# A multiply in place on VectorE, walked in the other order: four tokens outside, 128 expert rows inside

## The chip, the cores and the metric

The kernel runs on one core of one Trainium2 chip. The metric is the device time of one execution in microseconds. The kernel before was run three times, and one execution was profiled.

## What is computed

A stack of three transformer blocks on 256 tokens of width 1024, all in float32. Only the last part of the last block matters here, a mixture of very many tiny experts ("PEER"). Each token picks 8 x 16 experts out of 128 x 128, and for every picked expert a gelu of a dot product is weighted and used as the coefficient of that expert's output row:

```
def block(args):
    xt, it, gt = args
    u = expert_u[it]
    act = jax.nn.gelu(jnp.einsum('td,tkd->tk', xt, u))
    return jnp.einsum('tk,tkd->td', gt * act, expert_v[it])
```

The rest (latent attention, dilated attention, a linear recurrence, cross attention, MLPs) is matmul work that the change does not touch.

## The kernel before

Weights come in 564 units of up to 128 x 1024 float32 through SyncE's DMA queue. For each, ScalarE writes a rounded high part (`wh`, L851) and VectorE the low part (`wl`, L1359), and TensorE multiplies with three products (L346, L347, L348). Five programs, one per engine, are written out in a fixed order and meet at semaphores; nothing is reordered on its engine.

The expert part (`peer` in each program) has four stretches:

1. `eu`: the dot products of all 16384 experts with all 256 tokens, passed through gelu by ScalarE into one tile `C`, 128 partitions x 32768 float32. `C3` names it as (expert row i of 128, token t of 256): for a fixed token, neighbours in i lie 256 elements, 1024 bytes, apart; for a fixed i, neighbours in t lie side by side.
2. The selection: VectorE finds the top experts (hidden beside stretch 1), TensorE transposes the indices and gates into `selT`.
3. The one-hot stretch, which the change touches. For q = 0 to 63, four tokens at a time, two one-hot matrices per token are built in `one` (four buffers): VectorE does three of the second kind in one instruction (128 x 384, L1331) and one of the first kind (128 x 128, L1336; two where q is a multiple of 4), GpSimd one of each kind (L2168, L2169), ScalarE the rest in two steps (`dist`, then `one`, L839). TensorE multiplies the pairs into one PSUM bank, laid out as (token, expert row) with the rows side by side (L339). Then `times(q)` on VectorE multiplies the 4 x 128 numbers of the bank into `C` in place: 512 elements per partition, one instruction. It is written behind the one-hot instructions of q + 1, so VectorE's order is: 128 x 384 for q + 1, 128 x 128 for q + 1, `times(q)`.
4. `ev`: 128 weight units; for each i ScalarE and VectorE split `C3[:, i, :]` into `csh` and `csl`, TensorE accumulates in four banks. It starts with 16 products of `xT` with the identity. The split of the first coefficients waits for `times(63)`.

Helpers: `tt` (L1331) is a VectorE tensor-tensor instruction, `ts` (L1336) a tensor-scalar, `cp` (L1346) a copy, `act` (L839) a ScalarE activation. All have one line each, so rows are told apart by their tiles: `times` is "L1331 C<-psum,C 128x512".

Of the kernel before, what the change touches and what calls it, by code (L numbers as in the profile page):

```python
# [7 lines left out]
ALU = mybir.AluOpType  # L8
# [117 lines left out]
def buffers(nc, ctx):  # L126
# [4 lines left out]
    def sb(name, cols, dt=F32, where=ctx):  # L131
        count[0] += 1
        return where.enter_context(nc.sbuf_tensor(f"{name}_{count[0]}", [128, cols], dt))[:]
# [19 lines left out]
    m = b.mla = Bufs()  # L153
# [30 lines left out]
    for layer in range(2):  # L184
        s = ExitStack()
        m = Bufs()
# [10 lines left out]
    m = b.dil = Bufs()  # L197
# [15 lines left out]
    m = b.mix = Bufs()  # L213
# [38 lines left out]
    m = b.cross = Bufs()  # L252
# [13 lines left out]
    m = b.peer = Bufs()  # L266
    s = ExitStack()
    m.C = sb("C", 128 * 256, where=s)
    m.C3 = m.C.rearrange("p (i t) -> p i t", i=128)
    tail = [m.C[:, (64 + 8 * z) * 256:] for z in range(8)]  # L270
    m.sq, m.skTf, m.tmp = tail[0][:, 0:2048], tail[1][:, 0:2048], tail[4][:, 0:768]
    m.skT = m.skTf.rearrange("p (z n) -> p z n", z=16)
# [27 lines left out]
def cc(b, name, i=0, n=None):  # L300
    a, m = CON[name]
    return b.con[:, a + i:a + i + (m if n is None else n)]

def vc(b, name, i, n=1):
    a, m = VEC[name]
    return b.vec[:, a + i:a + i + n]
# [1006 lines left out]
def vector_program(e, b, S, at):  # L1314
# [4 lines left out]
    def op(i, mark=None):  # L1319
        i.then_inc(S.dve, 1)  # L1320
        n[0] += 1
        if mark:
            at[mark] = n[0]
        return n[0]

    def own():

        ve.wait_ge(S.dve, n[0])

    def tt(o, x, y, f, mark=None):  # L1330
        return op(e.tensor_tensor(o, x, y, f), mark)  # L1331

    def ts(o, x, s1, s2, f0, f1=None, mark=None):
        if f1 is None:
            return op(e.tensor_scalar(o, x, s1, None, f0), mark)
        return op(e.tensor_scalar(o, x, s1, s2, f0, f1), mark)  # L1336

    def stt(o, x, s, y, f0, f1, mark=None):
        return op(e.scalar_tensor_tensor(out=o, in0=x, scalar=s, in1=y, op0=f0, op1=f1), mark)  # L1339
# [5 lines left out]
    def cp(o, x, mark=None):  # L1345
        return op(e.tensor_copy(o, x), mark)  # L1346

    def red(o, x, f, mark=None):
        return op(e.tensor_reduce(o, x, AX.X, f), mark)

    def recip(o, x, mark=None):
        return op(e.reciprocal(o, x), mark)
# [10 lines left out]
    def unit(name, blk):  # L1363
        u = UNIT_OF[name, blk]
        ahead(u)
        return u

    def bank(*name):
        return b.psum[:, at[("bank",) + name], :]

    def phase(name):
        at["phase", "dve", name] = n[0]
        ve.wait_ge(S.pe, at["phase", "pe", name])
        ve.wait_ge(S.act, at["phase", "act", name])
        ve.wait_ge(S.pool, at["phase", "pool", name])
# [67 lines left out]
    def norm_x(tag, gain, shift, dst, sq, tmp):  # L1443
        def low(k):
            z = slice(k * 256, k * 256 + 256)
            if shift is None and k % 2:
                return
            ve.wait_ge(S.act, at[tag, "hi", k])
            if shift is None:
                tt(dst[1][:, z], sq[:, z], dst[0][:, z].bitcast(F32), ALU.subtract, mark=(tag, "lo", k))  # L1450
            else:
                stt(dst[1][:, z], sq[:, z], shift(k), dst[0][:, z].bitcast(F32), ALU.add, ALU.subtract,
                    mark=(tag, "lo", k))

        rsqrt(tag, tmp[:, 256:512], tmp[:, 512:768], tmp[:, 0:256])
        own()
        for k in range(8):
            z = slice(k * 256, k * 256 + 256)
            stt(sq[:, z], b.xT[:, z], gain(k), tmp[:, 0:256], ALU.mult, ALU.mult, mark=(tag, "scaled", k))
            if k:  # L1460
                low(k - 1)
        low(7)
# [521 lines left out]
    def peer():  # L1984
        m = b.peer
        phase("peer")
        norm_x("n6", lambda k: vc(b, "ffn", k), None, m.hh, m.sq, m.tmp)
        for c in range(16):
            unit("w_query_2", c)
        side = topk()  # L1990
        for c in range(128):
            unit("eu", c)
            if c % 2:
                next(side, None)
                if c // 2 == 55:
                    for _ in side:
                        pass
            next(side, None)
        g4 = m.sel[:, 2, :, :].rearrange("p t (h n) -> p (t h) n", h=8)
        gd = m.mr.rearrange("p (h n) -> p h n", n=16)  # L2000
        own()
        tt(gd, g4, g4[:, :, 0:1].broadcast_to([128, 16, 16]), ALU.subtract, mark="gate diff")
        ve.wait_ge(S.act, at["gate exp",])
        red(m.gs[:, 0:16], gd, ALU.add)
        own()
        recip(m.gs[:, 16:32], m.gs[:, 0:16])
        own()
        tt(g4, gd, m.gs[:, 16:32].unsqueeze(2).broadcast_to([128, 16, 16]), ALU.mult, mark="selected")
        for s, k in ((0, 2), (2, 1)):
            ve.wait_ge(S.pe, at["sel", "turned", s])  # L2010
            cp(m.selT[:, s:s + k, :], bank("sel", s)[:, 0:k * 256].rearrange("p (s t) -> p s t", s=k),
               mark=("selT", s))
        own()
        for z in range(2):
            ts(m.minus[z], m.selT[:, 2 * z, :], -1.0, None, ALU.mult, mark="minus")

        def times(q):
            v = m.C3[:, :, 4 * q:4 * q + 4]
            ve.wait_ge(S.pe, at["one", "mm", q])
            ve.wait_ge(S.act, at["eu", "out", 63])  # L2020
            tt(v, bank("one", q).rearrange("p (t i) -> p i t", t=4), v, ALU.mult, mark=("times", q))

        iota = cc(b, "iota")
        for q in range(64):
            o1, o2 = m.one[q % 4][:, 0], m.one[q % 4][:, 1]
            if q >= 4:
                ve.wait_ge(S.pe, at["one", "mm", q - 4])
            tt(o2[:, 0:3], iota.unsqueeze(1).broadcast_to([128, 3, 128]),
               m.selT[:, 1, 4 * q:4 * q + 3].unsqueeze(2).broadcast_to([128, 3, 128]), ALU.is_equal)
            for i in (0, 3) if q % 4 == 0 else (0,):  # L2030
                t = 4 * q + i
                ts(o1[:, i, :], iota, m.selT[:, 0, t:t + 1], m.selT[:, 2, t:t + 1], ALU.is_equal, ALU.mult,
                   mark=("one", "dve", q))
            if q:
                times(q - 1)
        times(63)

        def coef_low(i):
            ve.wait_ge(S.act, at["coef hi", i])
            tt(m.cs[i % 4][1], m.C3[:, i, :], m.cs[i % 4][0].bitcast(F32), ALU.subtract, mark=("coef", i))  # L2040

        for i in range(128):
            unit("ev", i)
            for k in range(2 if i == 0 else 0):
                coef_low(k)
            if i + 2 < 128:
                coef_low(i + 2)
        xt = m.C[:, 0:2048].rearrange("p (t n) -> p t n", t=2)
        ve.wait_ge(S.act, at["final square",])
        tt(m.fs[:, 4:6], m.fs[:, 0:4:2], m.fs[:, 1:4:2], ALU.add, mark="final sum")  # L2050
        ve.wait_ge(S.act, at["final sqrt",])
        recip(m.gs[:, 2:4], m.gs[:, 0:2])
        own()
        ve.wait_ge(S.norm_final, 16)
        for t in range(2):
            for h in range(2):
                z = slice(h * 512, h * 512 + 512)
                stt(xt[:, t, z], bank("acc", t, h), m.gs[:, 2 + t:3 + t], m.nf[:, z], ALU.mult, ALU.mult,
                    mark=("final", t))
# [170 lines left out]
def program(nc, d, out):  # L2230
    ctx = ExitStack()
    b, S, at = buffers(nc, ctx), semaphores(nc, ctx), Marks()
    idle = Tally()
    tensor_program(idle, b, S, at)
# [199 lines left out]
```

## Time and profile before

| | |
|---|---|
| median of three runs | 2235.43 us (2235.26 to 2236.53) |
| the profiled execution | 2235.26 us, of which the span is 2233.2 us |
| TensorE busy | 2035.8 us (91%) |
| VectorE busy | 1459.5 us (65%) |
| ScalarE busy | 1089.2 us (49%) |
| GpSimd busy | 172.2 us (8%) |

A share of the span is a mean over stretches with different limits. The 2.1 us between the span and the time lie before and after what the profile records.

### The profile page before, as it was taken

Reading aid. Unit: us, or ns where it says so; the run is one execution under the profiler, and the core shown is the slowest. Engines: PE = TensorE matmul, PEld = TensorE weight load, DVE = VectorE, ACT = ScalarE, POOL = GpSimd, SP = SyncE. Lnnn points to the kernel's source line nnn. Section 1 sums busy time; section 2 is a strip of 40 time slices with the busy share of each in tenths; the row PEclk is TensorE's granted clock in tenths of the full one; section 3 lists DMA queues with packets and bytes.
Section 4 is the critical chain, followed back from the end, with each engine's and each line's share of the span. In section 5 each row is a group of like instructions: output and inputs, shape, how many; then the busy total and the mean of one; then the engine's idle time right before and its main releaser. Section 6 shows DMA issues by size and latency. Waiting matters only on the chain.

```text
span 2233.2 us, 34387 instructions
## 1 busy us (share of the span) xinstructions
PE 2035.8 (91%) x14140; PEld 1873.7 (84%) x14140; DVE 1459.5 (65%) x2577; ACT 1089.2 (49%) x1676; POOL 172.2 (8%) x243
## 2 busy tenths in 40 slices
PE   2768999899999998998978889999999879999998
PEld 2646999789998978998858889999999767888886
DVE  6696885666766556744755444888886696555554
ACT  3544553335664145543654444444444695444444
POOL 3020000000000000000000000000000393000000
PEclk7879999889999699999899999999999999999999
DMA  6534687425554014665413434555555303555553
GB/s 261 195 118 147 209 282 250 157 95 201 205 170 147 10 52 157 189 189 165 175 66 123 146 122 158 171 189 184 185 188 183 112 1 113 189 188 189 188 189 122
DMA packets 97083, 356.20 MB, mean 160 GB/s; under 512 B 10704, under 2 KB 10832, under 8 KB 96544
## 3 DMA queue, kind: packets, MB, share of 16 engines
q1 hardware_dynamic: 83824, 305.04, 40.7%
q0 software_dynamic: 12672, 48.08, 6.9%
q8 instruction: 111, 1.82, 0.3%
q10 hardware_dynamic: 432, 0.90, 0.1%
q14 instruction: 44, 0.36, 0.1%
HBM read 352.93 MB, written 1.05 MB: 159 GB/s over the span
## 4 chain that ended last, share of the span: by engine, by line
PE 79%; DVE 15%; ACT 4%; DMA 1%; issue 1%; SPq 0%; POOL 0%; DVEq 0%; ACTq 0%
PE psum L346 23%; PE psum L347 22%; PE psum L348 22%; PE psum L339 10%; DVE C L1331 2%; PE psum L353 1%; DVE wl L1359 1%; DVE araw L1342 1%; DVE one L1331 1%; ACT work L839 1%; DVE one L1336 1%; DVE work L1339 1%; DMA first<-in_ada_w 1%; DVE first L1342 0%; ACT sqh L839 0%
## 5 line engine op out<-in xcount | busy, mean ns | idle before, releaser
L1359 DVE TENSOR_TENSOR wl<-raw,wh 128x1024 fp32r<-128x1024 f32 (+1 forms) x564 | 686.5, 1222 | 466.2 <-ACT wh L851 465.2
L851 ACT ACTIVATE wh<-raw 128x1024 fp32r<-128x1024 f32 (+1 forms) x564 | 592.7, 1052 | 466.0 <-PE psum L348 466.0
L346 PE MATMUL psum<-peer_hh,wh 128*128 128x256 f32 x1152 | 325.4, 282 | 4.1 <-DVE peer_hl L1331 4.0
L347 PE MATMUL psum<-peer_hl,wh 128*128 128x256 f32 x1152 | 324.5, 282 | 0.0
L348 PE MATMUL psum<-peer_hh,wl 128*128 128x256 f32 x1152 | 324.4, 282 | 0.0
L346 PEld LDWEIGHTS psum<-peer_hh,wh 128*128 128x128 f32 x1152 | 217.8, 189 | 5.4 <-DVE peer_hl L1331 4.4
L347 PEld LDWEIGHTS psum<-peer_hl,wh 128*128 128x128 f32 x1152 | 218.1, 189 | 0.0
L348 PEld LDWEIGHTS psum<-peer_hh,wl 128*128 128x128 f32 x1152 | 218.0, 189 | 0.0
L346 PE MATMUL psum<-wh,csh 128*128 128x512 f32 x512 | 202.3, 395 | 0.0
L347 PE MATMUL psum<-wl,csh 128*128 128x512 f32 x512 | 202.2, 395 | 0.0
L348 PE MATMUL psum<-wh,csl 128*128 128x512 f32 x512 | 202.2, 395 | 0.0
L346 PE MATMUL psum<-mlp_hh,wh 128*128 128x256 f32 x512 | 148.1, 289 | 8.3 <-DVE mlp_hl L1339 8.3
L347 PE MATMUL psum<-mlp_hl,wh 128*128 128x256 f32 x512 | 145.9, 285 | 0.0
L348 PE MATMUL psum<-mlp_hh,wl 128*128 128x256 f32 x512 | 145.8, 285 | 0.0
L347 PE MATMUL psum<-h1l,wh 128*128 128x256 f32 x512 | 144.1, 281 | 0.0
L346 PE MATMUL psum<-h1h,wh 128*128 128x256 f32 x512 | 144.1, 281 | 0.0
L348 PE MATMUL psum<-h1h,wl 128*128 128x256 f32 x512 | 144.1, 281 | 0.0
L346 PE MATMUL psum<-dil_hh,wh 128*128 128x256 f32 x448 | 137.9, 308 | 6.0 <-DVE dil_hl L1339 4.1
L347 PE MATMUL psum<-dil_hl,wh 128*128 128x256 f32 x448 | 130.2, 291 | 0.0
L348 PE MATMUL psum<-dil_hh,wl 128*128 128x256 f32 x448 | 130.2, 291 | 0.0
L346 PEld LDWEIGHTS psum<-wh,csh 128*128 128x128 f32 x512 | 96.0, 187 | 23.5
L348 PEld LDWEIGHTS psum<-wh,csl 128*128 128x128 f32 x512 | 96.0, 187 | 23.5
(412 smaller groups left out, 4603.4 us busy)
## 6 DMA issues: line engine op xcount, KB each, us to landing
raw<-in_mlp_w SPq DMA_DIRECT2D x128, 512.0 KB, 4.1
raw<-in_eu SPq DMA_DIRECT2D x128, 512.0 KB, 3.3
raw<-in_ev SPq DMA_DIRECT2D x128, 512.0 KB, 3.2
araw<-in_ada_w POOLq DMA_DIRECT2D x80, 512.0 KB, 4.2
raw<-in_dil_qk SPq DMA_DIRECT2D x48, 512.0 KB, 3.7
raw<-in_dil_v SPq DMA_DIRECT2D x24, 512.0 KB, 4.2
first<-in_ada_w SPq DMA_DIRECT2D x8, 1024.0 KB, 18.2
raw<-in_w_in SPq DMA_DIRECT2D x16, 512.0 KB, 3.3
```

What stands on the lines that cost most here:

```text
L339: i = e.matmul(o, l, r, start=start, stop=stop, skip_group_check=loose)
L346: e.matmul(o, l[0], r[0], start=start, stop=False, skip_group_check=loose)
L347: e.matmul(o, l[0], r[1], start=False, stop=False, skip_group_check=loose)
L348: i = e.matmul(o, l[1], r[0], start=False, stop=stop, skip_group_check=loose)
L353: t = e.transpose(o, i, ident)
L839: e.activation(o, i, f, **kw).then_inc(S.act, 1)
L851: e.activation(b.wh[v % NSPLIT][:, 0:cols], b.raw[v % NRAW][:, 0:cols], ACT.Copy).then_inc(S.hi, 1)
L1331: return op(e.tensor_tensor(o, x, y, f), mark)
L1336: return op(e.tensor_scalar(o, x, s1, s2, f0, f1), mark)
L1339: return op(e.scalar_tensor_tensor(out=o, in0=x, scalar=s, in1=y, op0=f0, op1=f1), mark)
L1342: return op(e.tensor_tensor_reduce(out=o, in0=x, in1=y, scale=1.0, scalar=init, op0=f0, op1=f1, accum_out=acc), mark)
L1359: e.tensor_tensor(b.wl[v % NSPLIT][:, 0:cols], b.raw[v % NRAW][:, 0:cols], b.wh[v % NSPLIT][:, 0:cols].bitcast(F32), ALU.subtract).then_in ...
```

## The change

`times` walks the same 512 elements in another order. Before, its inner dimension was the four tokens and its outer one the 128 rows; now the inner one is the 128 rows and the outer one the four tokens. The tile `C`, its layout, every other reader and writer, and the multiplication itself stay as they are; a second name for `C` with its dimensions swapped is added.

```
     m.C3 = m.C.rearrange("p (i t) -> p i t", i=128)
+    m.Ct = m.C.rearrange("p (i t) -> p t i", i=128)
...
         def times(q):
-            v = m.C3[:, :, 4 * q:4 * q + 4]
+            v = m.Ct[:, 4 * q:4 * q + 4, :]
             ve.wait_ge(S.pe, at["one", "mm", q])
             ve.wait_ge(S.act, at["eu", "out", 63])
-            tt(v, bank("one", q).rearrange("p (t i) -> p i t", t=4), v, ALU.mult, mark=("times", q))
+            tt(v, bank("one", q).rearrange("p (t i) -> p t i", t=4), v, ALU.mult, mark=("times", q))
```

## Rows read from the trace of the kernel before

**Rows 1.** The page: the chain that ended last, shares of the span by engine and line.

```profile
PE 79%; DVE 15%; ACT 4%; DMA 1%; issue 1%; SPq 0%; POOL 0%; DVEq 0%; ACTq 0%
PE psum L346 23%; PE psum L347 22%; PE psum L348 22%; PE psum L339 10%; DVE C L1331 2%; PE psum L353 1%; DVE wl L1359 1%; DVE araw L1342 1%; DVE one L1331 1%; ACT work L839 1%; DVE one L1336 1%; DVE work L1339 1%; DMA first<-in_ada_w 1%; DVE first L1342 0%; ACT sqh L839 0%
```

**Rows 2.** Busy time by stretch: eu's end, the gap, the one-hot stretch, ev.

```profile
core 0: us, PE busy (x) PEld busy (x) DVE busy (x) ACT busy (x) POOL busy (x), PEclk, DMA share, GB/s
1700.00:1760.00 60.00, 60.00 (x510) 60.00 (x509) 27.63 (x25) 27.12 (x31) 0.00 (x0) 1.00 0.55 184
1772.00:1859.00 87.00, 68.38 (x486) 58.69 (x487) 87.00 (x197) 83.51 (x212) 87.00 (x121) 1.00 0.00 1
1870.00:2223.00 353.00, 352.68 (x1512) 283.00 (x1510) 193.50 (x248) 169.65 (x249) 0.00 (x0) 1.00 0.54 180
```

**Rows 3.** The chain between 1799 and 1806 us: start, us, what.

```profile
by line: DVE C L1331 42.8%; DVE one L1331 33.3%; DVE one L1336 25.9%
...
1800.58 0.60 DVE C L1331
1801.18 0.47 DVE one L1331
1801.64 0.31 DVE one L1336
```

**Rows 4.** Groups by form, 1771.7 to 1859.5 us: count, busy and mean ns, idle before.

```profile
L839 ACT ACTIVATE one<-dist,selT,eq 128x128 f32<-128x128 f32 x106 | 52.3, 493 | 3.5
L2169 POOL TENSOR_SCALAR one<-con,selT 128x128 f32<-128x128 f32 x61 | 48.6, 796 | 0.0
L1331 DVE TENSOR_TENSOR C<-psum,C 128x512 f32<-128x512 f32 x62 | 42.0, 678 | 0.1
...
L1331 DVE TENSOR_TENSOR one<-con,selT 128x384 f32<-128x384 f32 x61 | 33.1, 542 | 0.0
L1336 DVE TENSOR_SCALAR one<-con,selT 128x128 f32<-128x128 f32 x76 | 27.3, 375 | 0.0
```

**Rows 5.** Timeline of ScalarE, 1800 us: two pairs of steps.

```profile
1800.18 0.39 ACT L839 ACTIVATE dist<-con,cand 128x128 f32<-128x128 f32 x1
1800.60 0.49 ACT L839 ACTIVATE one<-dist,selT,eq 128x128 f32<-128x128 f32 x1
1801.00 0.39 ACT L839 ACTIVATE dist<-con,cand 128x128 f32<-128x128 f32 x1
```

**Rows 6.** Timeline of the end of the one-hot stretch.

```profile
1859.44 0.69 DVE L1331 TENSOR_TENSOR C<-psum,C 128x512 f32<-128x512 f32 x1
...
1860.56 3.74 PE L339 MATMUL psum<-con,xT 128*128 128x128 f32 x32
1860.76 0.69 DVE L1331 TENSOR_TENSOR C<-psum,C 128x512 f32<-128x512 f32 x1 [0.63 <-PE psum L339]
1861.37 1.22 DVE L1359 TENSOR_TENSOR wl<-raw,wh 128x1024 fp32r<-128x1024 f32 x1
...
1862.50 1.09 DVE L1331 TENSOR_TENSOR csl<-C,csh 128x256 fp32r<-128x256 f32 x3
...
1864.06 0.48 PE L346 MATMUL psum<-wh,csh 128*128 128x512 f32 x1
```

**Rows 7.** VectorE's groups by form, whole span: two-input and one-input instructions.

```profile
L1359 DVE TENSOR_TENSOR wl<-raw,wh 128x1024 fp32r<-128x1024 f32 x556 | 679.1, 1227 | 461.4 <-ACT wh L851 460.5
L1331 DVE TENSOR_TENSOR csl<-C,csh 128x256 fp32r<-128x256 f32 x128 | 53.3, 418 | 0.0
...
L1331 DVE TENSOR_TENSOR na<-xT,ntmp 128x1024 f32<-128x1024 f32 x2 | 6.5, 3300 | 0.0
...
L1331 DVE TENSOR_TENSOR mla_hl<-psum,mla_hh 128x512 fp32r<-128x512 f32 x4 | 2.8, 692 | 5.5 <-ACT mla_hh L839 5.5
...
L1335 DVE TENSOR_SCALAR cross_work<-cross_work,cst 128x256 f32<-128x256 f32 x8 | 2.5, 350 | 0.1
...
L1335 DVE TENSOR_SCALAR memx<-memx,sm 128x1024 f32<-128x1024 f32 x2 | 1.4, 745 | 0.0
```

**Rows 8.** The copies of line 1346: ns min/median/max, first and last start.

```profile
L1346 DVE COPY xT<-mlp_sq x8: 376/380/382, 1048.5 to 1054.2; 128x256 f32<-128x256 f32 x8
L1346 DVE COPY k_tok<-kr x2: 419/422/426, 99.0 to 99.3; 128x512 f32<-128x512 f32 x2
```

**Rows 9.** TensorE's clock: two windows of low clock, and the first products.

```profile
750.00:760.00 10.00, 10.00 (x49) 10.00 (x48) 4.18 (x8) 0.00 (x0) 0.00 (x0) 0.50 0.01 2
...
1765.00:1770.00 5.00, 2.17 (x11) 2.04 (x10) 3.34 (x9) 3.31 (x9) 3.90 (x6) 0.52 0.00 0
...
1767.99 5.03 PE L339 MATMUL psum<-one 128*128 128x128 f32 x24 [2.83 <-POOL one L2169]
```

## The prediction, as it was put on record

> **What bounds the kernel now.** I read the page's chain first. Four fifths of it are TensorE; of the rest, `times` (the row "DVE C L1331") holds 2%, an unusual share for an instruction that runs 64 times [rows 1]. So I asked for the stretches around it. In `eu` and `ev` TensorE is busy all the time and VectorE half of it; in the one-hot stretch it is the other way round: VectorE is busy 87.00 of 87.00 us, GpSimd too, ScalarE 83.51, TensorE 68.38 [rows 2]. Then the chain inside the stretch: it runs through VectorE and nothing else, 0.60 us for `times`, 0.47 for the wide one-hot, 0.31 for the narrow one, again and again [rows 3]. VectorE's groups show 0.1 us of idle time in all before 62 `times` [rows 4]. The reader is to see that nothing else can hide a nanosecond added to `times` there. One round takes 0.60 + 0.47 + 0.31 = 1.38 us, and every fourth has a second narrow one, so 1.44 us on average.
>
> How much could a faster `times` give? ScalarE makes seven pairs of steps in four rounds, and a pair takes 0.82 us from start to start (1800.18 to 1801.00) [rows 5]; 7 x 0.82 / 4 = 1.435 us a round. ScalarE is as full as VectorE. A gain on VectorE alone would stop there, at next to nothing; a loss is paid in full.
>
> **The change, part by part.** Nothing is added or removed: the same 64 instructions of 512 elements, the same waits, the same tile. Only two access patterns change, and each has its own price.
>
> The PSUM side: before, neighbours were 128 elements (512 bytes) apart, now they are side by side. The row of a two-input instruction of the same size that reads PSUM densely takes 692 ns [rows 7]; `times`, with its jumps, takes 678 [rows 4]. So the jumps in PSUM cost nothing before, and making them dense gives nothing: 0, with 0 as both bounds.
>
> The `C` side, read and written: before, four neighbours of 16 bytes in all, then a jump of 1024 bytes; now every element is a jump of 1024 bytes, for the read and for the write. What does dense cost? Two-input instructions take 418 ns for 256 elements and 1227 for 1024 [rows 7], that is 1.05 ns an element and 149 ns fixed. 149 + 512 x 1.05 = 688: `times` at 678 runs at the dense rate. Groups of four are free.
>
> No two-input row has an inner jump in SBUF, so the price has to be bounded.
> - Below: 0. The engine asks for one element per 1.05 ns, and that may be slow enough for any address.
> - The nearest row: the copy `xT<-mlp_sq` reads its source in jumps of 256 and 64 bytes, never two neighbours together (it undoes a permutation of tokens), and writes densely. It takes 380 ns for 256 elements [rows 8]. What would a dense one take? One-input instructions between SBUF tiles move an element in (745 - 350) / 768 = 0.51 ns [rows 7], two at a time; the copy of 512 elements in runs of 32 takes 422 [rows 8], so a dense one of 256 would take 422 - 256 x 0.51 = 290. The jumps cost 90 ns. Spread over 128 pairs, each a step with a jump, that is 0.70 ns a step; spread over single elements 0.35.
> - Above: the slowest rows of a two-input instruction of any length are the two of `na<-xT,ntmp`, 3300 ns for 1024 elements [rows 7], beside GpSimd and the DMAs of the start. (3300 - 1227) / 1024 = 2.02 ns an element more.
>
> I take 0.70 ns: `times` makes one step per element, each with one jump on its read port, which is the copy's step. 512 x 0.70 = 0.36 us more per `times`, so about 1.04 us instead of 0.68. The low bound is 0, the high bound 512 x 2.02 = 1.03 us.
>
> How many of the 64 are on the path? `times(62)` and `times(63)` come after VectorE's last one-hot. Behind them TensorE has its own work: 32 records of products with the identity, 3.74 us from 1860.56, and `ev` starts at 1864.06, while VectorE was through with the first of its three low parts some 0.4 us after 1862.50 [rows 6]. VectorE has about 1.1 us to spare there. `times(63)` waited 0.63 us for TensorE, so `times(62)` grows into that wait, and `times(63)` grows by 0.36 into the 1.1. Both are hidden; if TensorE's identity products were not there, they would add 0.36. That leaves 62 on the path, the first ones too, because VectorE had been busy nearly without a break since `times(0)`.
>
> Sum: 62 x 0.36 = 22.3 us. The profiled execution took 2235.26 us, a span of 2233.2 and 2.1 around it; the median of the runs is 2235.43, 0.17 more. 2235.4 + 22.3 = 2257.7, say 2258.
>
> What is late next? Each `times` frees a PSUM bank, but there are eight and TensorE uses one a round. TensorE, ScalarE and GpSimd fill four buffers of `one` and then wait for TensorE's products of four rounds ago, so they go idle for 0.36 us a round and nobody waits for them. The weights of `ev` were fetched before. `C`'s layout is the same, so `csh` and `csl` cost what they did.
>
> **The clock.** With a round of 1.80 us TensorE issues 8 records in it where it had 1.44. The clock stood at 1.00 all through the stretch [rows 2], and at 0.50 between 750 and 760 us, where TensorE had 49 short records in 10 us without an idle gap on the page [rows 9]; the new rate is 8 / 1.80 x 10 = 44. So a fall from 2.4 to 1.2 GHz can't be excluded. At 0.52 the first 24 records took 5.03 us [rows 9], 1.68 for a round's eight, still under 1.80: it would not bind in the stretch. But the identity products would take up to 3.7 us more, and the first products of `ev` something until the clock is back. I put that at 5 us if it comes, one chance in four, and leave it out of the likeliest sum.
>
> **The rivals.**
> - *Not slower: the jumps are free.* VectorE would keep its one element per 1.05 ns for any address, as it does with jumps of 512 bytes in PSUM. For it: that very PSUM side, and that a two-input instruction asks for half as much per port as a copy that moves pairs. Against it: the copy's 90 ns. It decides the sign from a price under 0.07 us per `times` (4.5 us / 62), a duration of up to 750 ns. Time 2235.4. The Trainium skill, "VectorE: DVE Perf Modes", section "Mode 1× (REGULAR) — the baseline", speaks for this one: the mode of one result per cycle makes no assumptions, and strides and PSUM operands all work in it; by that rule alone the time stays 2235.4.
> - *The write pays as the read does.* The copy wrote densely, so nothing of its 90 ns is for writes. If the write's jump costs another 0.70 ns, one behind the other: 62 x 0.72 = 44.6 us, 2280. If it costs more, up to the high bound: 62 x 1.03 = 64 us, 2299, or a little beyond.
> - *The weak form*: 0.35 ns an element, 512 x 0.35 x 62 = 11 us, 2246.
> - *Faster*: only if the dense PSUM read is worth something after all. The row of 692 ns speaks against it, and ScalarE's 1.435 us a round caps it at a fraction of a microsecond.
>
> **How the numbers follow.** What a measurement of this kernel can tell from no change is about 0.2%, 4.5 us. Likeliest, a price near one jump's (from 0.5 ns an element to a second full step of 1.05): 0.50, with its own range of 2250 to 2274, the clock's 5 us taken in. Write pays too: 0.18. Weak form: 0.09. Free: 0.20. Faster: 0.03. So slower 0.77, same 0.20, faster 0.03. The range has to reach down to the free case (without it more than 2 in 10 would be out) and up to most of the write's case: 2234 to 2302, the high bound of 2299 and half of the clock's 5 us.
>
> **What would show it.** Right: `times` between 0.95 and 1.25 us in the group of 62, the chain still VectorE alone, the stretch longer by 62 times the growth, `eu` and `ev` as they were, ScalarE and GpSimd idle in every round. Wrong in the size: another duration of `times`, and I would then look at which side, read or write, makes it. Wrong in the mechanism: `times` at 0.68 (free), or a growth that the stretch does not show (a slack I missed), or TensorE's clock at 0.5 at the stretch's end and a late start of `ev`.

## The result, and the profile after

The changed kernel took 2269.76 us (median of four runs, 2269.29 to 2275.85), the kernel before 2235.35 (four runs). The ratio is 1.0172, with a 95% interval of 1.0155 to 1.019: 35 to 42 us slower, against the 22 that the prediction put at the likeliest. A second series of five runs gave 2270.61 and a ratio of 1.0163 (1.0147 to 1.018).

The profiled execution took 2275.26 us, with a span of 2273.5, so it is one of the longer ones. Its windows by stretch, columns as in [rows 2]:

```profile
1772.00:1900.00 128.00, 86.23 (x493) 75.49 (x494) 126.27 (x200) 83.96 (x212) 91.20 (x121) 0.84 0.00 1
1912.00:2223.00 311.00, 311.00 (x1335) 249.78 (x1334) 173.35 (x223) 151.63 (x222) 0.00 (x0) 1.00 0.57 188
```

`eu` and `ev` are as full as they were [rows 2]: TensorE is busy in all of 1700 to 1760 us and in all 311 us of the second line. What was an 87 us stretch is now 128, VectorE is busy in 126.27 of it, ScalarE in 84 and GpSimd in 91: two engines that were full now wait. Column seven is new: TensorE's granted clock, 1.00 before, is 0.84 on average. The groups of the stretch, against [rows 4]:

```profile
L1332 DVE TENSOR_TENSOR C<-psum,C 128x512 f32<-128x512 f32 x63 | 81.8, 1298 | 3.4 <-PE psum L340 3.3
...
L840 ACT ACTIVATE one<-dist,selT,eq 128x128 f32<-128x128 f32 x107 | 52.8, 494 | 38.8 <-PE psum L340 36.5
...
L2170 POOL TENSOR_SCALAR one<-con,selT 128x128 f32<-128x128 f32 x61 | 48.9, 802 | 0.0
L2169 POOL TENSOR_SCALAR one<-con,selT 128x128 f32<-128x128 f32 x61 | 44.6, 731 | 30.5 <-PE psum L340 30.3
...
L1332 DVE TENSOR_TENSOR one<-con,selT 128x384 f32<-128x384 f32 x62 | 34.1, 550 | 0.0
```

(The lines are one further down than before, since the change added one: GpSimd's L2170 is the L2169 of [rows 4]. In some of the experiments below they are two further down or more.) `times` went from 678 to 1298 ns, the wide one-hot beside it hardly moved, from 542 to 550. The timeline of VectorE shows the new round, 2.00 us from one `times` to the next where it was 1.38:

```profile
1778.39 1.31 DVE L1332 TENSOR_TENSOR C<-psum,C 128x512 f32<-128x512 f32 x1
1779.61 0.55 DVE L1332 TENSOR_TENSOR one<-con,selT 128x384 f32<-128x384 f32 x1
1780.08 0.39 DVE L1337 TENSOR_SCALAR one<-con,selT 128x128 f32<-128x128 f32 x1
1780.39 1.29 DVE L1332 TENSOR_TENSOR C<-psum,C 128x512 f32<-128x512 f32 x1
```

From start to start a `times` now holds 1.21 to 1.22 us (1778.39 to 1779.61) where it held 0.60 [rows 3], 0.61 to 0.62 more. 62 x 0.61 = 37.8 us: that is the change's whole cost within its interval. This execution can be added up more closely. The way from the start of `times(0)` to the first product of `ev` was 93.99 us before and is now 134.28, 40.3 us longer. Of these, 62 multiplies make 37.8; VectorE waited seven times for TensorE between two `times`, 1.6 us in all, where it had not waited before; and TensorE's eight records of the last round took 2.04 us at a granted clock of 0.50, so that its products with the identity began 0.9 us later behind `times(62)` (2.04 us after its start, before 1.12).

The end of the stretch, to be held against [rows 6]:

```profile
1898.73 1.31 DVE L1332 TENSOR_TENSOR C<-psum,C 128x512 f32<-128x512 f32 x1
...
1900.77 3.80 PE L340 MATMUL psum<-con,xT 128*128 128x128 f32 x32
1901.02 1.31 DVE L1332 TENSOR_TENSOR C<-psum,C 128x512 f32<-128x512 f32 x1 [0.98 <-PE psum L340]
...
1904.33 0.48 PE L347 MATMUL psum<-wh,csh 128*128 128x512 f32 x1
```

The first product of `ev` comes 3.56 us after the identity products began, and came 3.50 after them before: the last two multiplies cost nothing themselves, as the prediction had it.

### The profile page after: what moved, and what is told of

Its sections match the earlier page's. It is cut to its first block, busy times and chain, and to the rows that moved or that the text cites. A ratio compares the mean times of both kernels' runs of the same rounds, so it can differ in the third digit from the quotient of the medians.

```text
span 2273.5 us, 34387 instructions
## 1 busy us (share of the span) xinstructions
PE 2050.6 (90%) x14140; PEld 1886.1 (83%) x14140; DVE 1499.0 (66%) x2577; ACT 1089.3 (48%) x1676; POOL 176.3 (8%) x243
## 3 DMA queue, kind: packets, MB, share of 16 engines
q1 hardware_dynamic: 83824, 305.04, 40.3%
HBM read 352.93 MB, written 1.05 MB: 156 GB/s over the span
## 4 chain that ended last, share of the span: by engine, by line
PE 81%; DVE 10%; ACT 6%; issue 2%; DMA 1%; SPq 0%; DVEq 0%; ACTq 0%; POOL 0%
PE psum L347 22%; PE psum L348 22%; PE psum L349 22%; PE psum L340 13%; PE psum L354 1%; ACT one L840 1%; DVE wl L1360 1%; DVE araw L1343 1%; ACT work L840 1%; DVE work L1340 1%; DMA first<-in_ada_w 1%; ACT dist L840 1%; DVE first L1343 0%; ACT sqh L840 0%; DMA araw<-in_ada_w 0%
## 5 line engine op out<-in xcount | busy, mean ns | idle before, releaser
L340 PE MATMUL psum<-one 128*128 128x128 f32 x512 | 90.8, 335 | 44.9 <-ACT one L840 23.3
L340 PEld LDWEIGHTS psum<-one 128*128 128x128 f32 x512 | 79.6, 238 | 56.2 <-ACT one L840 27.5
```

What stands on the lines that cost most here:

```text
L340: i = e.matmul(o, l, r, start=start, stop=stop, skip_group_check=loose)
```

## Experiments: where the 1298 ns come from

The question was which side of the access makes the cost, and whether anything else than its length costs time. Four kernels hold eight kinds of multiply each, by q mod 8, so that one profile shows eight samples of every kind beside the same neighbours. The edits are abridged here: a number in front of an instruction is the value of q mod 8 for which it runs.

**Read and write apart.** `s3` is 512 columns of scratch, `toks` is the changed view of `C`, `rows` the old one.

```diff
+            own()                      # waits for the VectorE instruction before
+            0: tt(rows, ps_jump, rows)         1: tt(rows, ps "(i t) -> i t", rows)
+            2: tt(toks, ps "(i t) -> t i", toks)   3: tt(toks, ps_dense, toks)
+            4: tt(two, ps_dense, two)          # two tokens, 128 rows, two tokens
+            5: tt(s_dense, ps_dense, toks)     6: tt(toks, ps_dense, s_dense)
+            7: tt(s_dense, ps_dense, s_dense)
```

> The multiply's pattern changes with q mod 8, so that one profile holds eight of each; every multiply first waits for the VectorE instruction before it. From 4 on, the coefficients written are not the reference's. 0: as before, groups of four rows in C, jumps in PSUM. 1: the same in C, PSUM dense. 2: jumps in C, jumps of 16 bytes in PSUM. 3: as changed. 4: two tokens side by side, then a jump. 5: reads C with jumps, writes a dense scratch. 6: reads the scratch densely, writes C with jumps. 7: scratch to scratch, dense. Known: 0 takes 678 ns, 3 takes 1298. Theory (the prediction's step, corrected in size): the read's jump alone makes the cost: 1 and 7 at 680 to 692, 2 at 1298, 5 at 1298, 6 at 690. Rival 1, read and write each pay 0.6 ns an element: 5 and 6 at about 990 each. Rival 2, only reading and writing the same place with jumps is dear: 5 and 6 both below 750. Rival 3, the write alone: 5 at 690, 6 at 1298. Pattern 4: 680 if two hits on a 16-byte line are enough, about 990 if each change of line costs.

The timeline of VectorE in it, from a kind 2 to the next kind 1 (the line of kind 2 comes first):

```profile
1786.98 1.30 DVE L1333 TENSOR_TENSOR C<-psum,C 128x512 f32<-128x512 f32 x1
...
1789.42 1.30 DVE L1333 TENSOR_TENSOR C<-psum,C 128x512 f32<-128x512 f32 x1
...
1791.60 0.72 DVE L1333 TENSOR_TENSOR C<-psum,C 128x512 f32<-128x512 f32 x1
...
1793.15 1.05 DVE L1333 TENSOR_TENSOR sel<-psum,C 128x512 f32<-128x512 f32 x1
...
1795.08 1.06 DVE L1333 TENSOR_TENSOR C<-psum,sel 128x512 f32<-128x512 f32 x1
...
1797.19 0.69 DVE L1333 TENSOR_TENSOR sel<-psum,sel 128x512 f32<-128x512 f32 x1
...
1798.82 0.69 DVE L1333 TENSOR_TENSOR C<-psum,C 128x512 f32<-128x512 f32 x1 [0.21 <-PE psum L341]
...
1800.79 0.69 DVE L1333 TENSOR_TENSOR C<-psum,C 128x512 f32<-128x512 f32 x1 [0.56 <-PE psum L341]
```

All eight samples of a kind agree within 0.04 us. The read alone costs 0.36 us, the write alone 0.37, both together 0.62: a little less than their sum. That is rival 1 of this experiment, at 1.05 us where it said 0.99; the theory on record with it, that the read makes all of it, fell. The PSUM side is nothing in either order, 16-byte jumps included.

**Two hits on a line.** All 64 multiplies as kind 4.

```diff
-            v = m.Ct[:, 4 * q:4 * q + 4, :]
+            v = m.Ct[:, 4 * q:4 * q + 4, :].rearrange("p (u v) i -> p u i v", u=2)
...
-            tt(v, bank("one", q).rearrange("p (t i) -> p t i", t=4), v, ...)
+            tt(v, bank("one", q).rearrange("p (u v i) -> p u i v", u=2, v=2), v, ...)
```

> All 64 multiplies walk C two tokens side by side, then 128 rows, then the other two tokens: half the jumps of the change. If two hits on a line are enough (the rule on lines of 16 bytes): 678 ns a multiply, 2235, same as before. If each change of line costs what it costs in the change, 1.2 ns: 256 jumps, 678 + 256 x 1.2 less the 128 free ones, about 830 to 990 ns, 2245 to 2254.

Measured: 2234.74 us, ratio 1.0005 (0.9993 to 1.0017), no difference from before. A multiply took 715 ns, 0.04 us above the old one, which 62 times would be 2.3 us, less than this comparison can tell. Half of the change's jumps cost a sixteenth of its price, so it isn't the jumps that are counted, but whether a jump is followed by a neighbour.

**How large a step.**

```diff
+            own()
+            n_ = (1, 2, 3, 4, 8, 16, 32, 64)[q % 8]
+            v = m.C[:, 0:512 * n_].rearrange("p (k n) -> p k n", n=n_)[:, :, (q // 8) % n_]
+            tt(v, bank("one", q), v, ALU.mult)
```

> In place on C with one constant step between neighbours, PSUM dense; the step goes with q mod 8: 4, 8, 12, 16, 32, 64, 128, 256 bytes. Every multiply first waits for the one before it on VectorE; the coefficients are not the reference's. Theory, lines of 16 bytes: 4 and 8 bytes at 680 to 692 ns (two hits or more), 12 bytes in between (some lines hit once), 16 bytes and more all at about 1298, whatever the step. Rival, it is the size of the jump (a bank that comes back at some power of two): 16 to 64 bytes cheaper than 256, growing with the step. Rival 2, any step above 4 bytes costs: 8 bytes already above 1000.

One set in the timeline of VectorE, steps of 4, 8, 12, 16, 32, 128 and 256 bytes (at 64 bytes it took 1.07 us):

```profile
1785.21 0.69 DVE L1333 TENSOR_TENSOR C<-psum,C 128x512 f32<-128x512 f32 x1
...
1787.28 0.69 DVE L1333 TENSOR_TENSOR C<-psum,C 128x512 f32<-128x512 f32 x1 [0.65 <-PE psum L341]
...
1788.90 0.89 DVE L1333 TENSOR_TENSOR C<-psum,C 128x512 f32<-128x512 f32 x1 [0.20 <-PE psum L341]
...
1790.86 1.11 DVE L1333 TENSOR_TENSOR C<-psum,C 128x512 f32<-128x512 f32 x1
...
1792.89 1.09 DVE L1333 TENSOR_TENSOR C<-psum,C 128x512 f32<-128x512 f32 x1
...
1796.80 1.16 DVE L1333 TENSOR_TENSOR C<-psum,C 128x512 f32<-128x512 f32 x1
...
1799.09 1.30 DVE L1333 TENSOR_TENSOR C<-psum,C 128x512 f32<-128x512 f32 x1
```

Both the theory and its first rival hold a part. Up to 8 bytes nothing, at 12 bytes (lines of 16 hit once or twice) a third of the full price, from 16 bytes on 0.4 us; and then a second rise, over 128 bytes (0.47) to 256 bytes, where it is the 0.61 of the change.

**One side at a time, by step; and the other factor from SBUF.**

```diff
+            own()
+            0..2: tt(s3, ps, step(4, 16, 64))   3..5: tt(step(4, 16, 64), ps, s3)
+            6: tt(step(4), ps, step(64))        7: tt(toks, s_dense, toks)
```

> One side at a time, and the size of the step. By q mod 8; each multiply waits for the VectorE instruction before it, and the coefficients are not the reference's. 0, 1, 2: read from C in steps of 16, 64, 256 bytes, write dense. 3, 4, 5: read dense, write in steps of 16, 64, 256 bytes. 6: read in steps of 256, write in steps of 16. 7: in place with jumps of 1024, but the other factor from SBUF instead of PSUM. Known: one side at 1024 bytes 1.05 us, both 1.31, both at 16 to 64 bytes 1.09, dense 0.69. Theory A: a side costs 0.36 us for any step of 16 bytes or more, and two sides meet each other more seldom when the step is small: 0 to 5 all at 1.05, 6 at 1.1 to 1.3. Theory B: the copy in steps of 64 and 256 bytes shows that small steps are cheaper by themselves (0.35 ns a line instead of 0.7): 0 and 3 at 0.87, 2 and 5 at 1.05, 6 at 1.2. For 7: 1.31 if the other factor's place is nothing to it, more if the two reads share what the jumps need.

```profile
1769.27 1.08 DVE L1333 TENSOR_TENSOR sel<-psum,C 128x512 f32<-128x512 f32 x1 [1.69 <-PE psum L341]
...
1773.05 1.05 DVE L1333 TENSOR_TENSOR sel<-psum,C 128x512 f32<-128x512 f32 x1
1775.36 1.10 DVE L1333 TENSOR_TENSOR C<-psum,sel 128x512 f32<-128x512 f32 x1
...
1779.20 1.07 DVE L1333 TENSOR_TENSOR C<-psum,sel 128x512 f32<-128x512 f32 x1
1781.01 1.13 DVE L1333 TENSOR_TENSOR C<-psum,C 128x512 f32<-128x512 f32 x1
...
1799.67 1.38 DVE L1333 TENSOR_TENSOR C<-sel,C 128x512 f32<-128x512 f32 x1
```

The lines are the kinds 0, 2, 3, 5, 6 and 7; the steps of 64 bytes, kinds 1 and 4, took 1.02 to 1.04 us in all their samples. One side alone costs 0.34 to 0.41 us for any step from 16 bytes up. That is theory A. So the second rise in the run before is not a dearer read or a dearer write: it is what the two do to each other, 0.4 us for both in small steps (hardly more than one side), 0.61 in large ones. Kind 7 took 1.38 in six of its eight samples and 1.32 in two; why is not shown.

**Copies, another place, straddled lines.**

```diff
+            own()
+            0: cp(s3, C dense)   1: cp(s_dense, toks)   2: cp(toks, s_dense)
+            3: cp of 256, source "p (r s l) -> p l s r", as in mlp
+            4: tt(toks 128 tokens away, ps_dense, toks)
+            5: pairs of tokens (4q+3, 4q+4), (4q+7, 4q+8)
+            6: tt(m.C3[:, :, 4q+2:4q+6], ps_jump, the same)   7: as before
```

> Eight kinds by q mod 8, each waiting for the VectorE instruction before it; the coefficients are not the reference's. 0: copy of 512 elements, dense to dense. 1: copy that reads with jumps of 1024 bytes. 2: copy that writes with them. 3: copy of 256 in the pattern of xT<-mlp_sq (380 ns before). 4: the changed multiply, but written 128 tokens away from where it reads. 5: pairs of tokens that straddle a 16-byte line. 6: groups of four rows that straddle a line two and two. 7: as before. Expected: 0 at 420 (the copy in runs of 32 took 422), 3 at 380. If the prediction's price per step (0.70 ns over 256 steps) holds for copies, 1 at 600; if a jump costs a copy what it costs the multiply (1.2 ns a step, 256 steps), 730 or more. 4 at 1298 if reading and writing the same place is not the cause, 680 to 990 if it is. 5: 1298 if one hit per line is what costs, 680 if only neighbours matter. 6: 680 to 700.

Kinds 4, 5, 6 and then 0, 1 and 2 in the timeline (kind 3 took 0.38 us):

```profile
1788.45 1.29 DVE L1333 TENSOR_TENSOR C<-psum,C 128x512 f32<-128x512 f32 x1 [0.35 <-PE psum L341]
...
1790.62 1.16 DVE L1333 TENSOR_TENSOR C<-psum,C 128x512 f32<-128x512 f32 x1
...
1792.67 0.69 DVE L1333 TENSOR_TENSOR C<-psum,C 128x512 f32<-128x512 f32 x1
...
1796.19 0.43 DVE L1348 COPY sel<-C 128x512 f32<-128x512 f32 x1
...
1797.50 0.76 DVE L1348 COPY sel<-C 128x512 f32<-128x512 f32 x1
...
1799.13 0.77 DVE L1348 COPY C<-sel 128x512 f32<-128x512 f32 x1
```

Reading and writing the same place is not the cause (1.29 elsewhere too). Neighbours across a 16-byte boundary don't help each other: pairs that straddle it take 1.16 to 1.21, aligned ones 0.72. Groups of four that straddle it two and two stay at 0.69. A copy that jumps by 1024 bytes on one side takes 0.33 us more than a dense one.

Here the Trainium skill's rule ("SBUF — State Buffer", section "Specifications (TRN2)": lines of 16 bytes, at least two hits on each for full bandwidth) agrees with where the cost begins: the boundary, the length of a line and the number of hits. The second rise between 64 and 256 bytes comes on top of that. What I had made of the rule, half the bandwidth and so 0.54 us for a multiply, is not what was measured: 0.36 for one side and 0.62 for both. Its sum of 2269 us, next to the measured 2269.76, is luck.

**Without the other engines.** 24 multiplies put where TensorE, ScalarE and GpSimd have nothing to do.

```diff
+        for r in range(4):
+            for o, x, y in ((rows, p_jump, rows), (toks, p3, toks), (o3, p3, toks),
+                            (toks, p3, o3), (by4, ps, by4), (by64, ps, by64)):
+                own()
+                tt(o, x, y, ALU.mult)
         tt(g4, gd, ..., ALU.mult, mark="selected")
```

> 24 multiplies more, six kinds four times, put before the gates are normalised, when TensorE, ScalarE and GpSimd have nothing to do (values of eu as the other factor, so the coefficients are not the reference's): groups of four as before; jumps in place; read alone; write alone; in place in steps of 16 and of 256 bytes. The filler run had TensorE busier and its multiplies at 1405 ns instead of 1298. Theory: what a jump costs has a part that comes from the other engines' traffic in SBUF, so with all of them idle the jumps in place take 1.1 to 1.2 us, the groups of four still 0.69. Rival: the price is VectorE's own, and here too 1.29 to 1.31; the filler's 1405 then has another cause.

VectorE's instructions on `C` in that window, ns min/median/max and first and last start:

```profile
L1332 DVE TENSOR_TENSOR C<-psum,C x16: 691/1161/1268, 1763.2 to 1787.9; 128x512 f32<-128x512 f32 x16
L1332 DVE TENSOR_TENSOR one<-psum,C x4: 1005/1006/1008, 1765.2 to 1784.7; 128x512 f32<-128x512 f32 x4
L1332 DVE TENSOR_TENSOR C<-psum,one x4: 1014/1016/1018, 1766.2 to 1785.8; 128x512 f32<-128x512 f32 x4
```

The least of the 16 are the groups of four, the greatest the jumps in place: 1268 ns, where the stretch has 1299. The steps of 16 bytes took 1054 to 1055 ns here and those of 256 bytes 1268, so the second rise is there with the other engines idle as well. A side alone is at 1006 and 1016, where the stretch has 1.05. The price is VectorE's own to 95%; 0.03 us of it appear only beside the other engines. Neither number of the expectation was met; the rival was nearer.

## Experiments: what the rest of the kernel does with it

**Two multiplies, every second one.** The new order for some q alone:

```diff
-            v = m.C3[:, :, 4 * q:4 * q + 4]
+            if q >= 62:        # the other kernel: if q % 2 == 0:
+                v = m.Ct[:, 4 * q:4 * q + 4, :] ...
```

> The new order for q = 62 and 63 alone, the old one for the rest. By the prediction these two lie beside TensorE's products with the identity: each 0.62 us longer, time within 0.1% of before. By the rival that all 64 are on the path: 1.2 us more, which shows in the profile as a later first product of ev, 1.2 us later, rather than in the times.

Measured: ratio 1.0004 (0.9993 to 1.0015). In its timeline the two multiplies take 2.63 us together, and the first product of `ev` still comes 3.49 us after the identity products:

```profile
1857.66 2.63 DVE L1333 TENSOR_TENSOR C<-psum,C 128x512 f32<-128x512 f32 x2
...
1858.79 3.74 PE L341 MATMUL psum<-con,xT 128*128 128x128 f32 x32
...
1862.28 0.48 PE L348 MATMUL psum<-wh,csh 128*128 128x512 f32 x1
```

> The new order for even q alone: 32 of 64, 31 of them on the path. If the cost is 0.61 us an instruction and nothing else: 31 x 0.61 = 19 us, 2254. If part of the change's 38 us comes from TensorE's clock, which in the profile of the change stands at about 0.84 in the stretch, and the clock stays at 1.00 here, no more than 19; if the clock falls here too, 20 to 22.

Measured: 2252.18 us, ratio 1.0076 (1.0052 to 1.01), so 12 to 22 us for 31 multiplies on the path; 19 was expected. The clock stayed at 1.00. The interval is wide, but the profile is close: from the start of `times(0)` to that of `times(62)` it was 107.98 us against 89.37 before, 18.6 more for 31 multiplies in the new order, 0.60 each. VectorE was busy in 105.98 of the 106 us from 1770 to 1876. Yet the chain between 1772 and 1898 us, which takes in the start of `ev`, does not name it:

```profile
by line: PE psum L341 40.7%; ACT one L841 23.4%; ACT dist L841 12.8%; issue 9.1%; PE psum L348 4.6%; PE psum L350 4.6%; PE psum L349 4.6%; ACTq L65 0.4%
```

**The clock.** The changed kernel again, and one with more work for TensorE:

> The changed kernel again, as the measure for the filler kernel beside it: 2269 to 2276. By 62 x 0.61 us alone it would be 2235.4 + 37.8 = 2273.

```diff
-            for i in range(4):
+            for i in (0, 1, 0, 1, 2, 3):
                 mm(ps[:, i * 128:i * 128 + 128], o2[:, i, :], o1[:, i, :], True, True, ...)
```

> The changed kernel, but TensorE does the first two products of every round twice (the same numbers into the same bank): 12 records a round instead of 8, still under the round's 2.05 us at full clock. If part of the change's cost is TensorE's falling clock, this keeps it up: clock 1.00 in the stretch, VectorE's waits for TensorE gone, 1 to 3 us faster than the changed kernel. If the clock costs nothing there: the same within 1 us. If the clock stays low all the same, 12 records take 2.5 us, more than a round, and it is 20 us or more slower.

The changed kernel: 2270.61 us. With the filler: 2270.49, ratio to before 1.0165 (1.0146 to 1.0184). The window of the stretch in the filler kernel and in the repeated changed kernel:

```profile
1772.00:1898.00 126.00, 99.74 (x764) 89.94 (x765) 125.49 (x201) 83.56 (x212) 87.02 (x120) 1.00 0.00 1
```

```profile
1772.00:1898.00 126.00, 84.81 (x486) 74.00 (x485) 124.45 (x199) 84.70 (x214) 92.74 (x122) 0.85 0.00 1
```

The filler did keep the clock up, 1.00 for 0.85. Its multiplies, ns min/median/max, and one round of VectorE:

```profile
L1332 DVE TENSOR_TENSOR C<-psum,C x64: 1304/1430/1495, 1769.8 to 1896.0; 128x512 f32<-128x512 f32 x64
...
1842.12 1.47 DVE L1332 TENSOR_TENSOR C<-psum,C 128x512 f32<-128x512 f32 x1
1843.33 0.69 DVE L1332 TENSOR_TENSOR one<-con,selT 128x384 f32<-128x384 f32 x1
1843.80 0.48 DVE L1337 TENSOR_SCALAR one<-con,selT 128x128 f32<-128x128 f32 x1
1844.07 1.43 DVE L1332 TENSOR_TENSOR C<-psum,C 128x512 f32<-128x512 f32 x1
```

The rows of the multiplies are longer, 1430 ns at the median instead of 1299, but the multiplies are not slower. From start to start one holds VectorE for 1.21 us (1842.12 to 1843.33), as in the changed kernel. The rows of the dense one-hots beside it are longer too, 0.69 instead of 0.55 and 0.48 instead of 0.39, and the wide one still holds 0.47 us. What grew is the end of each row, which lies over the next instruction; what makes it grow is open. The round is even shorter, 1.95 us where it was 2.00: VectorE never waits for TensorE between two `times`, and the narrow one-hot holds 0.26 us on average where it held 0.32.

From the start of `times(0)` to the first product of `ev` the filler kernel took 129.52 us and the repeated changed kernel 133.10, so in these two executions the stretch was 3.6 us shorter with the clock up. Of that, 0.9 us are the waits for TensorE that are gone, and most of the rest is the narrow one-hot, whose change no run explains. The times of the whole kernel can't show it: each ratio is known to 4 us either way. So this run bounds what the low clock costs and does not isolate it. The opposite, two of four products left out:

> The changed kernel with two of the four products per round left out (the coefficients of two of four tokens are then not the reference's). TensorE has 4 records a round instead of 8; the filler had 12. If TensorE's reads slow the jumping multiply in proportion, (1405 - 1298) / 4 = 27 ns a record: 1298 - 107 = 1190 ns, and the stretch 6 to 7 us shorter. If they don't: 1298.

One execution took 2272.34 us, with the clock at 0.50 all through the stretch and the multiplies at 1284 ns (1274 to 1296), not 1190. From start to start a multiply held 1.19 us with 4 records a round, 1.21 with 8 and 1.21 with 12: TensorE's work beside it changes the multiply by 0.02 us at most. With 4 records VectorE did not wait for TensorE between two `times`, though the clock was 0.50; with 8 and the clock going up and down it did. In these executions the low clock cost what TensorE's eight records then took beyond the round, and nothing else is seen.

**Is a faster multiply worth anything?** The kernel before, with half of the rows left out:

```diff
-            v = m.C3[:, :, 4 * q:4 * q + 4]
+            v = m.C3[:, 0:64, 4 * q:4 * q + 4]
...
-            tt(v, bank("one", q).rearrange("p (t i) -> p i t", t=4), v, ...)
+            tt(v, bank("one", q).rearrange("p (t i) -> p i t", t=4)[:, 0:64, :], v, ...)
```

> The kernel before, but each multiply covers only the first 64 of the 128 rows (half of the gates are left out). VectorE needs 0.27 us less a round, 1.17 instead of 1.44. The prediction said that a gain on VectorE alone gives next to nothing since ScalarE needs 1.435 us a round: 2235 to 2233. Rival: ScalarE and GpSimd are only paced by VectorE, and the stretch shrinks by 62 x 0.27 = 17 us: 2218.

Measured: 2238.71 us, ratio 1.0024 (1.0013 to 1.0036): not faster, rather 5 us slower. The chain inside its stretch:

```profile
by line: POOL one L2169 70.0%; POOL one L2168 43.5%
...
1799.60 0.58 POOL one L2168
1800.18 0.94 POOL one L2169
```

The multiply takes 425 ns, VectorE idles 15.3 us before its multiplies, and a round is 1.52 us of GpSimd alone. GpSimd's L2169 takes 952 ns here and 796 in the kernel before [rows 4], its L2168 takes 600 and took 681; together they are longer than before. So the next wall is GpSimd, not ScalarE, and GpSimd's own pace changes with VectorE's. What makes it change is not shown.

## Why the prediction was near, and what it missed

- **The bound**: right. VectorE's `times` had no cover; 62 x 0.61 = 37.8 us of growth is the measured difference within its interval.
- **PSUM side at nothing**: right (kinds 0 and 1 both 0.69, 2 and 3 both 1.30).
- **The read at 0.70 ns an element, 0.36 us**: the size is what the read alone costs, 0.36. The way there had a flaw that did no harm. The copy's row was counted by pairs, 128 steps; a copy of 512 with 1024-byte jumps would have been put at 0.43 + 256 x 0.70 ns = 0.61 us, and took 0.76. The row's jumps cost 0.35 ns an element (90 ns for 256) and those of 1024 bytes 0.65 (0.33 us for 512). Counting the row by pairs doubled its price, and its jumps of 64 and 256 bytes were half as dear as these; whether their size is the reason no run shows. The two errors cancelled, so that the 0.70 ns met the multiply's read is luck.
- **The write at nothing**: this is the term that was mis-sized. The likeliest sum charged "one jump on its read port" and left the write to a rival of 0.18. It costs 0.37 us alone and 0.26 on top of the read, 62 x 0.26 = 16 us. The gap between 2258 and the 2270 to 2274 that medians and ratio give is 12 to 16. The copy's row wrote densely and said nothing about writes; with no row for it, the even assumption would have been that it costs what the read does. The rival did assume that, 2280, and was too high because the two overlap in part. The measured 2270 lies between the two cases, 12 us above the one and 10 below the other.
- **62 of 64 on the path**: right. The last two alone cost nothing, and the 31 of every second multiply cost 0.60 us each.
- **The free case**: wrong, the jumps are not free. The rule of the Trainium skill that spoke for it ("VectorE: DVE Perf Modes", "Mode 1× (REGULAR) — the baseline") agrees with the rows on PSUM, and in SBUF with those of steps up to 8 bytes and of aligned groups of two or four (0.69 to 0.72 us), and not with the others.
- **The clock**: it did fall, to 0.84 in the profile, with the one chance in four. Where it would cost was wrong. The prediction had it free inside the stretch, since eight records would take 1.68 us of a round of 1.80, and dear behind it. In the profile eight records at low clock took 1.9 to 2.04 us of a round of 2.00, and VectorE waited 1.6 us for them; 0.9 more came from the last round. The products with the identity ran at 0.99 and took 3.80 us, where they had taken 3.74. That is 2.5 us in place of 5, in one execution; in the repeated one it was 0.9.
- **"The chain still VectorE alone"**: wrong. In the profile after, the chain between 1800 and 1808 us is 51.7% TensorE and 46% ScalarE, though VectorE is busy 126.27 of 128 us. The low clock is not the reason: with every second multiply changed it stood at 1.00, and the chain there too ran through TensorE and ScalarE. Why the chain leaves VectorE stays open. That VectorE paces the stretch is read from its busy time and from the sum of its steps from start to start, which gives the measured growth.
- **A gain would stop at ScalarE's 1.435 us**: no gain is right, the engine wrong; it is GpSimd, at 1.52. It was full before too, 87.00 of 87 us [rows 2].

## What to carry to other kernels

In SBUF, let the innermost walk of a VectorE access touch at least two float32 of the same aligned 16 bytes, on the read and on the write; then any jump behind them is nearly free, and PSUM took jumps of 16 and 512 bytes at full speed. When a row prices one side of an access, charge the other side too until a row says it is free. And before hoping for a gain on the busiest engine, look for one that is equally full by start-to-start time: its own pace may depend on the first. A row's length is not what an instruction holds its engine for; take the time from its start to the start of the next.

## What the runs showed of the hardware

- VectorE, float32, two inputs, 512 elements: dense or groups of four 0.69 us; aligned pairs 0.72; one side in steps of 16 bytes or more 1.02 to 1.14; both sides in steps of 16 to 64 bytes 1.03 to 1.13, of 128 bytes 1.14 to 1.19, of 256 or 1024 bytes 1.29 to 1.33. A second reading or writing side is thus almost free in small steps and not in large ones.
- With the second factor also from SBUF, jumps in place took 1.38 us instead of 1.30 in six of eight samples.
- The other engines change the price of jumps little: 1268 ns with all of them idle, 1299 in the stretch. The aligned groups of four took 691 ns when quiet and 0.69 in the stretch.
- A row can grow without its instruction holding the engine longer: with 12 records of TensorE a round at a clock of 1.00 the multiplies' rows were 1430 ns and the wide one-hots' 0.69 us, and from start to start they held 1.21 and 0.47, as with 8 records.
